# A decoder layer on eight cores: the order of weight loads behind the first projection

## The chip, the cores and the metric

The kernel runs on the 8 cores of one Trainium2 chip. Each core has a TensorE (PE, matmuls), a VectorE (DVE), a ScalarE (ACT), a GpSimd (POOL) and a SyncE (SP), and 16 DMA engines that bring data from HBM. SP does no arithmetic here; it issues nearly all plain loads, in the order of its program. The engines run their own programs and meet at semaphores. The metric is the device time of the slowest core, in microseconds; the median of the runs is taken.

## What is computed

One decoder layer for 512 tokens of width 1024, in float32. The sequence is causal; each core computes the 64 tokens that are its own and whatever of the earlier tokens these need.

```python
ada = jax.nn.silu(c) @ w_ada[l] + b_ada[l]
sh1, sc1, g1, sh2, sc2, g2 = jnp.split(ada, 6, axis=-1)
h = _rmsnorm(x, norm1_g[l]) * (1.0 + sc1[:, None]) + sh1[:, None]
z = h @ w_in[l] + b_in[l]
mq, mk, mv, mo, mi, mf, aq, ak, av, iq, ik, iw = _split_cols(z)
...
hm = _headnorm(hm, out_norm_m[l]).astype(x.dtype) * jax.nn.sigmoid(mo)   # hm: mLSTM of mq, mk, mv
ha = _headnorm(ha, out_norm_a[l]).astype(x.dtype)                        # ha: top-k attention
y = jnp.concatenate([hm, ha], axis=-1) @ w_out[l]
x = x + g1[:, None] * y
h2 = _rmsnorm(x, norm2_g[l]) * (1.0 + sc2[:, None]) + sh2[:, None]
x = x + g2[:, None] * _peer(h2, w_peer_q[l], peer_sub_keys[l], peer_u[l], peer_v[l])
return _rmsnorm(x, final_g)
```

`_peer` picks 16 of 16384 single-neuron experts per token and head, fetches their rows and sums them up.

## The kernel before

All weights come from HBM once, each core reading all of them. The first part of the program, up to about 156 us, is a stream of weight loads with compute beside it; the second is 61 indirect gathers of whole expert rows (1 MiB each) and 6 of half rows, issued by GpSimd.

**First stage.** Loop over eight blocks `kb` of the model width. For each, VectorE computes two columns of the ada vectors by `ada_sum(n)` (L821: a product with `silu(c)` summed along the row, on one chunk of 128 x 1024), then scales `x` to `h`, and TensorE projects it with a block of `w_a` in split precision. Chunks come in pairs, `ada_load(q)` brings chunks 2q and 2q+1 (1 MiB). Pairs 0 to 7 belong to this loop. Pairs 8 to 11 hold the eight chunks of `g1` (`ada_sum(16)` to `ada_sum(23)`), which are used at scattered places behind it: chunks 16, 17 and 18 within the index scores, 19 between two rounds of `best_keys`, 20 behind the decay products, 21 to 23 late, ahead of the second half of `cat`. A pair has one of five slots, and `ada_load(q)` waits for `ada_used` of the slot's last use.

**Second stage.** TensorE multiplies the core's own `h` by eight blocks of `w_qo` (`own_queries(kb)`, `own_gates(kb)`, raw weights of 0.5 MiB in three slots) and all of `h` by eight blocks of `w_v` (`value_product(kb)`, L1228 to L1230). Its order is: own 0, 1, 2, value 0, 1, own 3, value 2, own 4, 5, value 3, own 6, value 4, own 7, `gate_columns`, value 5, 6, 7. The last matmul of `own_gates(kb)` counts `qo_done`. Value weights come two blocks at a time (`wv_load`, 0.5 MiB); ScalarE rounds each block (`value_high`, L594) and GpSimd or VectorE takes the rest (`value_low`, L500 and L949; this counts `wv_low`). VectorE meanwhile runs the top-k search on the scores (`best_keys`), `rows_ready`, then `zq`, the decay and the masked logits; ScalarE runs the conv taps and their silu between the `value_high` steps, in program order.

**Third stage.** `ada_sum(24)` to `ada_sum(27)` use the two `ada_wide` pairs (`block_pair_load(WIDE)` and `(WIDE + 2)`), and `ada_sum(26)` stands ahead of the mLSTM output. Then come the output projection with `wout` (`project`, behind the semaphore `wout_in` 64, so all four pieces), the second norm, the routing and the gathers.

**SP's program.** SP executes its loads strictly in order, and a wait ahead of one load holds back all behind it. The waits that the change touches:

```python
def ada_load(q):    # q >= 5: wait ada_used >= 2 * (q - 5) + 2
def wqo_load(kb):   # kb >= 3: wait qo_done >= kb - 2
def wv_load(i):     # i >= 2: wait wv_low >= 2 * (i - 2) + 2
def wout_load(k):   # k = 0: wait h_low and h_own >= 8;  k > 0: wait ada_used >= 2 * (6 + k) + 2
```

Behind the reordered list SP goes on with `block_pair_load(0)`, `(2)`, `block_load(4)`, `block_load(LATE)`, `wq_load(0)`, the first `ada_wide` pair, `ada_low` and the second `ada_wide` pair, which waits for `v_used` 6.

Of the kernel before, what the change touches and what calls it, by code (L numbers as in the profile page):

```python
# [88 lines left out]
def build_layer(nc, x_in, cols_in, rows_in, ada_in, w_a, w_qo, w_v, g2_in, wout_in, wq_in, keys_in, experts, out):  # L89
# [185 lines left out]
    with ctx:  # L275
        names = {}

        def S(name):

            if name not in names:  # L280
                names[name] = ctx.enter_context(nc.semaphore(name))
            return names[name]
# [11 lines left out]
        def ada_pair(q):  # L294
            slot = q % ADA_PAIRS
            return ada_raw[:, slot, :, :] if slot < ADA_RAW else ada_early[:, slot - ADA_RAW, :, :]
# [6 lines left out]
        def block_pair(m):  # L303
            if m < 4:
                return ada_side[:, m:m + 2, :]
            if m >= RAW:
                return ada_side[:, m - RAW:m - RAW + 2, :]
            if m < WIDE:
                return ada_low[:, :, :]
            return ada_wide[:, (m - WIDE) // 2, :, :]  # L310

        def ada_block(m):

            if m in (4, LATE):
                return ada_side[:, 4, :] if m == 4 else ada_late[:, :]
            return block_pair(m - m % 2)[:, m % 2, :]
# [5 lines left out]
        def block_load_sem(m):  # L322
            return S(block_in[m][0])
# [16 lines left out]
        @block.sync  # L340
        def _(sp):
            for k in range(4):
                sp.dma_start(x[:, 2 * k:2 * k + 2, :], x_in[:, 2 * k:2 * k + 2, :]).then_inc(S(f"xq_in{k}"), 16)

            def ada_load(q):

                if q >= ADA_PAIRS:
                    sp.wait_ge(S("ada_used"), 2 * (q - ADA_PAIRS) + 2)
                sp.dma_start(ada_pair(q), ada_in[q]).then_inc(S(f"ada_in{q % ADA_PAIRS}"), 16)

            def block_load(m):

                rows = ada_in[(ADA_DVE + m) // 2].rearrange("p a d -> (p a) d")
                sp.dma_start(ada_block(m), rows[m % 2 * P:(m % 2 + 1) * P, :]).then_inc(block_load_sem(m), 16)

            def block_pair_load(m):

                sp.dma_start(block_pair(m), ada_in[(ADA_DVE + m) // 2]).then_inc(block_load_sem(m), 16)

            def wa_load(kb):  # L360
                if kb >= WA_SLOTS:
                    sp.wait_ge(S("wa_low"), kb - WA_SLOTS + 1)
                    sp.wait_ge(S("wa_own"), kb - WA_SLOTS + 1)
                sp.dma_start(wa_raw[:, kb % WA_SLOTS, :], w_a[kb]).then_inc(S(f"wa_in{kb % WA_SLOTS}"), 16)

            def wqo_load(kb):
                if kb >= WQO_SLOTS:
                    sp.wait_ge(S("qo_done"), kb - WQO_SLOTS + 1)
                sp.dma_start(wqo_raw[:, kb % WQO_SLOTS, :], w_qo[kb]).then_inc(S(f"wqo_in{kb % WQO_SLOTS}"), 16)

            def wv_load(i):
                if i >= 2:

                    sp.wait_ge(S("wv_low"), 2 * (i - 2) + 2)
                sp.dma_start(wv_raw[:, 2 * (i % 2):2 * (i % 2) + 2, :], w_v[i]).then_inc(S(f"wv_in{i % 2}"), 16)

            def wout_load(k):

                if k == 0:
                    sp.wait_ge(S("h_low"), KB)  # L380
                    sp.wait_ge(S("h_own"), KB)
                else:
                    sp.wait_ge(S("ada_used"), 2 * (6 + k) + 2)
                sp.dma_start(wout[:, 2 * k:2 * k + 2, :], wout_in[:, 2 * k:2 * k + 2, :]).then_inc(S("wout_in"), 16)


            for k in range(KB):
                ada_load(k)
                wa_load(k)
            ada_load(8)  # L390
            wqo_load(0)
            wv_load(0)
            wqo_load(1)
            wqo_load(2)
            wv_load(1)
            ada_load(9)
            ada_load(10)
            ada_load(11)
            wout_load(0)
            wqo_load(3)  # L400
            wqo_load(4)
            wv_load(2)
            wout_load(1)
            wqo_load(5)
            wqo_load(6)
            wout_load(2)
            wv_load(3)
            wqo_load(7)
            wout_load(3)
            block_pair_load(0)  # L410
            block_pair_load(2)
            block_load(4)
            sp.wait_ge(S("qo_done"), 6)
            block_load(LATE)

            def wq_load(p):
                sp.dma_start(wq[:, p, :, :], wq_in[p]).then_inc(S(f"xq_in{p}"), 16)

            sp.wait_ge(S("v_used"), 2)
            wq_load(0)  # L420
            sp.wait_ge(S("v_used"), 4)
            block_pair_load(WIDE)
            sp.wait_ge(S("col_tr"), 1)
            block_pair_load(LOW)
            sp.wait_ge(S("v_used"), 6)
            block_pair_load(WIDE + 2)
            sp.wait_ge(S("v_done"), NT)
            wq_load(3)
            for side in range(2):
                sp.dma_start(keys[64 * side:64 * side + 64, :, :], keys_in[side]).then_inc(S("keys_in"), 16)  # L430
            for m in (0, 2):
                sp.wait_ge(S("ada_mm"), m + 2)
                block_pair_load(RAW + m)
            for p in (1, 2):
                sp.wait_ge(S("ada_used"), ADA_G1 + 5 + 2 * p)
                wq_load(p)

            def wg2_load(k):
                sp.dma_start(wg2[:, 2 * k:2 * k + 2, :], g2_in[:, 2 * k:2 * k + 2, :]).then_inc(S("end_in"), 16)


            for k in range(2):
                sp.wait_ge(S("proj_done"), k + 1)
                wg2_load(k)
            sp.wait_ge(S("proj_done"), 4)
            wg2_load(2)
            wg2_load(3)

            sp.wait_ge(S("x2_ready"), KB)
            sp.dma_start(row_end[:, :], rows_in[:, R_G2:R_END]).then_inc(S("end_in"), 16)  # L450
            sp.wait_ge(S("out_ready"), 1)
            sp.dma_start(out, y_gain[:, :]).then_inc(S("out_saved"), 16)
            sp.wait_ge(S("out_saved"), 16)
# [1270 lines left out]
```

## Time and profile before

| | us |
|---|---|
| median of 3 runs | 375.56 |
| lowest and highest of them | 374.39, 377.67 |
| the profiled execution, its own time | 376.68 |
| its span on the slowest core (core 2) | 374.5 |
| spans of the eight cores | 369.6 to 374.5 |
| busy: PE, DVE, ACT, POOL | 272.9, 243.5, 147.8, 105.8 |
| DMA: moved, mean rate over the span | 117.55 MB, 314 GB/s |

The profile is one execution, seen on core 2 unless a group says otherwise. Its parts used here: the page, the chain of waits (what each step on the way to the end was released by), timelines of one engine (start, duration, line, engine, operation, output<-inputs, and in brackets the idle time ahead of it and what ended it), and tables by stage, which give for each stretch the busy time of each engine, TensorE's granted clock (1.00 is full), the mean busy share of the 16 DMA engines and the rate. Shares slightly above 1 come from packets that are put into a stretch as a whole. SPq is SP's queue: its rows are the issue of a load and not its transfer.

### The profile page before, as it was taken

The page shows a single profiled execution, that of the slowest core. Times are in us where ns is not written, and L with a number is a line of the kernel's source. Part 1 is how long each engine was busy: PE and PEld are TensorE (multiplying, and loading weights), DVE is VectorE, ACT ScalarE, POOL GpSimd, SP SyncE. Part 2 cuts the span into 40 slices and gives each one's busy share as a digit, 9 for nine tenths or more (in the row PEclk, how much of TensorE's full clock was granted, in tenths as well). Part 3 has the DMA queues.
Part 4 walks back from the last instruction along what each step waited for, and adds up shares of the span by engine and source line. Part 5 has one row for each costly group of instructions (what it writes and reads, how often), then busy time and mean ns, then how long its engine had stood idle before and what let it go on. Part 6 is the DMA issues. An engine that isn't in the chain of part 4 may idle for free.

```text
span 374.5 us, 4452 instructions; the slowest of 8 cores (369.6 to 374.5 us)
## 1 busy us (share of the span) xinstructions
PE 272.9 (73%) x1488; PEld 169.1 (45%) x1488; DVE 243.5 (65%) x568; ACT 147.8 (39%) x372; POOL 105.8 (28%) x111
## 2 busy tenths in 40 slices
PE   6799899987998979996446876097662555657554
PEld 2666465666786746884233332063220332223232
DVE  2688896799799788884883446953439734333353
ACT  1732333794776522245252323332322522222233
POOL 2000000272683000176415344055332263340000
PEclk9999999998999999997858589779655585556996
DMA  7999999999999999699999999999999999999980
GB/s 169 314 340 332 337 335 327 340 329 349 294 312 340 318 341 320 245 275 298 336 330 334 332 340 332 340 333 333 326 331 338 336 317 338 328 340 334 325 285 33
DMA packets 18330, 117.55 MB, mean 314 GB/s; under 512 B 2178, under 2 KB 2178, under 8 KB 6530
## 3 DMA queue, kind: packets, MB, share of 16 engines
q0 software_dynamic: 9648, 67.11, 53.9%
q1 hardware_dynamic: 8514, 50.08, 40.9%
q8 instruction: 12, 0.20, 0.3%
q14 instruction: 10, 0.08, 0.1%
q10 hardware_dynamic: 146, 0.07, 0.1%
HBM read 117.00 MB, written 0.26 MB: 313 GB/s over the span
## 4 chain that ended last, share of the span: by engine, by line
DMA 56%; PE 20%; DVE 13%; issue 4%; ACT 3%; POOL 2%; SPq 1%; POOLq 0%; DVEq 0%; ACTq 0%
DMA ring<-in_experts,expert 19%; DMA ring_more<-in_experts,expert 8%; DMA ring<-in_experts,half_row 8%; DMA ada_wide<-in_ada 5%; PE bank L1593 5%; DMA ada_early<-in_ada 5%; DMA wa_raw<-in_w_a 4%; DMA ada_raw<-in_ada 4%; DMA wqo_raw<-in_w_qo 3%; PE bank L1228 2%; POOL ring L542 2%; PE bank L1229 1%; PE bank L1296 1%; PE bank L1230 1%; DVE ada_raw L821 1%
## 5 line engine op out<-in xcount | busy, mean ns | idle before, releaser
L1593 PE MATMUL bank<-ring,diag 128*64 128x256 f32 x352 | 68.1, 530 | 50.0 <-ACT diag L790 47.9
L1196 DVE CUSTOM_DVE_ANT_0 dot_junk<-ring,h_tok 128x1024 f32<-128x1024 f32 x44 | 53.4, 1224 | 59.3 <-DMA ring<-in_experts,expert 56.1
L1593 PEld LDWEIGHTS bank<-ring,diag 128*64 128x64 f32 x352 | 35.9, 187 | 86.3 <-issue 83.1
L542 POOL DMA_INDIRECT ring<-in_experts,expert x41 | 46.1, 1125 | 100.3 <-PE bank L1593 57.3
L1593 PE MATMUL bank<-ring_more,diag 128*64 128x256 f32 x160 | 32.4, 526 | 29.3 <-ACT diag L790 29.3
L786 ACT ACTIVATE gelu<-dots 128x1 f32<-128x1 f32 x64 | 12.9, 201 | 93.7 <-DVE dots L1196 93.5
L1196 DVE CUSTOM_DVE_ANT_0 dot_junk<-ring_more,h_tok 128x1024 f32<-128x1024 f32 x20 | 24.3, 1224 | 29.8 <-DMA ring_more<-in_experts,expert 29.6
L1593 PEld LDWEIGHTS bank<-ring_more,diag 128*64 128x64 f32 x160 | 15.8, 182 | 45.8 <-issue 44.3
L542 POOL DMA_INDIRECT ring_more<-in_experts,expert x20 | 22.2, 1109 | 36.7 <-PE bank L1593 34.9
L500 POOL TENSOR_TENSOR wv_lo<-wv_raw,wv_hi 128x512 fp32r<-128x512 f32 x5 | 7.2, 1452 | 76.1 <-DVE score L922 69.0
L790 ACT ACTIVATE diag<-half_sum,coef 128x64 f32<-128x64 f32 x64 | 22.3, 348 | 13.3 <-PE bank L1593 11.6
L1228 PE MATMUL bank<-hs,wa_hi 128*128 128x512 f32 x48 | 19.9, 416 | 0.9 <-DVE hs L878 0.9
L787 ACT ACTIVATE coef<-gelu,gate 128x1 f32<-128x1 f32 x64 | 18.8, 294 | 2.1
L1230 PE MATMUL bank<-hs,wa_hi 128*128 128x512 f32 x48 | 18.8, 391 | 0.0
L1229 PE MATMUL bank<-hs,wa_lo 128*128 128x512 f32 x48 | 18.7, 390 | 0.0
L1621 PE MATMUL bank<-wg,silu_rep 128*64 128x512 f32 x32 | 18.7, 682 | 0.0
L821 DVE CUSTOM_DVE_ANT_0 ada_early<-ada_early,silu_bc 128x1024 f32<-128x1024 f32 x12 | 14.4, 1221 | 5.0 <-DMA ada_early<-in_ada 4.6
L588 ACT ACTIVATE wa_hi<-wa_raw 128x768 fp32r<-128x768 f32 x8 | 6.8, 846 | 26.6 <-DMA wa_raw<-in_w_a 26.6
L479 POOL TENSOR_TENSOR taps<-taps 128x511 f32<-128x511 f32 (+2 forms) x12 | 14.5, 1212 | 5.6 <-DVEq L967 4.7
L821 DVE CUSTOM_DVE_ANT_0 ada_raw<-ada_raw,silu_bc 128x1024 f32<-128x1024 f32 x12 | 14.7, 1255 | 0.9 <-DMA ada_raw<-in_ada 0.7
L1228 PEld LDWEIGHTS bank<-hs,wa_hi 128*128 128x128 f32 x48 | 9.0, 187 | 11.0 <-DVE hs L878 8.0
L1228 PE MATMUL bank<-wv_hi,hs 128*128 128x512 f32 x32 | 14.0, 436 | 0.0
(300 smaller groups left out, 515.6 us busy)
## 6 DMA issues: line engine op xcount, KB each, us to landing
wa_raw<-in_w_a SPq DMA_DIRECT2D x8, 896.0 KB, 14.8
ada_raw<-in_ada SPq DMA_DIRECT2D x6, 1024.0 KB, 17.6
ada_early<-in_ada SPq DMA_DIRECT2D x6, 1024.0 KB, 19.6
wqo_raw<-in_w_qo SPq DMA_DIRECT2D x8, 512.0 KB, 14.3
wout<-in_wout SPq DMA_DIRECT2D x4, 1024.0 KB, 13.3
ada_side<-in_ada SPq DMA_DIRECT2D x4, 1024.0 KB, 16.2
wq<-in_wq SPq DMA_DIRECT2D x4, 1024.0 KB, 17.5
wg<-in_g SPq DMA_DIRECT2D x4, 1024.0 KB
```

Source lines behind the costliest of these rows:

```text
L479: ins = pool.tensor_tensor(acc, acc, taps[:, c % 2, back, 0:T - back], ALU.add)
L542: pool.indirect_dma_start(out=ring_slot(n), out_offset=None, in_=experts, in_offset=bass.IndirectOffsetOnAxis(ap=expert[:, pair, k:k + 1], ...
L786: own.do(A(gelu[:, n:n + 1], dots[:, n:n + 1], ACT.Gelu))
L787: own.do(A(coef[:, n:n + 1], gelu[:, n:n + 1], ACT.Copy, scale=gate[:, pair, k:k + 1]))
L790: A(diag[:, n % 2, :], half_sum[:, 0:OWN], ACT.Copy, scale=coef[:, n:n + 1]).then_inc(S("diag"), 1)
L821: V.tensor_tensor_reduce(out=chunk, in0=chunk, in1=silu_bc[:, :], scale=1.0, scalar=0.0, op0=ALU.mult, op1=ALU.add, accum_out=ada_acc[:, n ...
L1196: V.tensor_tensor_reduce(out=dot_junk[:, n % 2, :], in0=ring_slot(n)[:, 0:D], in1=h2_tok[:, :], scale=1.0, scalar=0.0, op0=ALU.mult, op1=A ...
L1228: mm(dst, a_hi, b_hi, start=start, stop=False, skip_group_check=True)
L1229: mm(dst, a_lo, b_hi, start=False, stop=False, skip_group_check=True)
L1230: return mm(dst, a_hi, b_lo, start=False, stop=stop, skip_group_check=True)
L1593: ins = mm(y_bank[k][below(half), 0:D // 4], diag[:, n % 2, :], v[:, c], start=(n == 0), stop=(n == SLOTS - 1))
L1621: ins = mm(end_bank[0][below(k), :], silu_rep[:, kb, :], wg2[:, kb, c], start=(kb == 0), stop=False)
```

## The change

Only SP's list of loads behind the first stage is written in another order. Ada pair 9 goes ahead of query blocks 1 and 2 and of value pair 1; value pair 1 goes ahead of query block 2; pair 10 stays ahead of query block 3; pair 11 goes behind query block 5; `wout` piece 0 goes behind query block 6, and the other three pieces to the end. No load, wait condition, slot or instruction of another engine changes.

```diff
             wqo_load(0)
             wv_load(0)
+            ada_load(9)
             wqo_load(1)
+            wv_load(1)
             wqo_load(2)
-            wv_load(1)
-            ada_load(9)
             ada_load(10)
-            ada_load(11)
-            wout_load(0)
             wqo_load(3)
             wqo_load(4)
             wv_load(2)
+            wqo_load(5)
+            ada_load(11)
+            wqo_load(6)
+            wout_load(0)
+            wqo_load(7)
+            wv_load(3)
             wout_load(1)
-            wqo_load(5)
-            wqo_load(6)
             wout_load(2)
-            wv_load(3)
-            wqo_load(7)
             wout_load(3)
```

SP's queue before, from value pair 0 to the release of query block 3 (`ada_early` and `ada_raw` are the slots of the ada pairs; in brackets the semaphores waited for):

```order
L375 DMA wv_raw<-in_w_v 128x1024
L369 DMA wqo_raw<-in_w_qo 128x1024 x2
L375 DMA wv_raw<-in_w_v 128x1024
L349 DMA ada_early<-in_ada 128x2048 [waits ada_used]
L349 DMA ada_raw<-in_ada 128x2048 [waits ada_used] x2
L384 DMA wout<-in_wout 128x2048 [waits h_own,h_low]
L369 DMA wqo_raw<-in_w_qo 128x1024 [waits qo_done] x2
```

And the same place after:

```order
L375 DMA wv_raw<-in_w_v 128x1024
L349 DMA ada_early<-in_ada 128x2048 [waits ada_used]
L369 DMA wqo_raw<-in_w_qo 128x1024
L375 DMA wv_raw<-in_w_v 128x1024
L369 DMA wqo_raw<-in_w_qo 128x1024
L349 DMA ada_raw<-in_ada 128x2048 [waits ada_used]
L369 DMA wqo_raw<-in_w_qo 128x1024 [waits qo_done] x2
```

Pair 9 (`ada_early`) is now the second row; one `ada_raw` pair and the first `wout` piece no longer stand ahead of the query block that waits for `qo_done`.

The rest of the list before, from value pair 2 to the `ada_side` pairs:

```order
L375 DMA wv_raw<-in_w_v 128x1024 [waits wv_low]
L384 DMA wout<-in_wout 128x2048 [waits ada_used]
L369 DMA wqo_raw<-in_w_qo 128x1024 [waits qo_done] x2
L384 DMA wout<-in_wout 128x2048 [waits ada_used]
L375 DMA wv_raw<-in_w_v 128x1024 [waits wv_low]
L369 DMA wqo_raw<-in_w_qo 128x1024 [waits qo_done]
L384 DMA wout<-in_wout 128x2048 [waits ada_used]
```

And after:

```order
L375 DMA wv_raw<-in_w_v 128x1024 [waits wv_low]
L369 DMA wqo_raw<-in_w_qo 128x1024 [waits qo_done]
L349 DMA ada_raw<-in_ada 128x2048 [waits ada_used]
L369 DMA wqo_raw<-in_w_qo 128x1024 [waits qo_done]
L384 DMA wout<-in_wout 128x2048 [waits h_own,h_low]
L369 DMA wqo_raw<-in_w_qo 128x1024 [waits qo_done]
L375 DMA wv_raw<-in_w_v 128x1024 [waits wv_low]
L384 DMA wout<-in_wout 128x2048 [waits ada_used] x3
```

The query blocks (`wqo_raw`) move up, each with its own wait on TensorE, and three `wout` pieces stand together at the end.

## Rows read from the trace of the kernel before

**Rows 1.** The page: the span, and the rate in 40 equal slices of it.
```profile
span 374.5 us, 4452 instructions; the slowest of 8 cores (369.6 to 374.5 us)
...
GB/s 169 314 340 332 337 335 327 340 329 349 294 312 340 318 341 320 245 275 298 336 330 334 332 340 332 340 333 333 326 331 338 336 317 338 328 340 334 325 285 33
```

**Rows 2.** The chain of waits: start us, duration us, what.
```profile
73.03 13.10 DMA wqo_raw<-in_w_qo
...
108.85 20.11 DMA ada_wide<-in_ada
...
156.36 1.13 POOL ring L542
```

**Rows 3.** Table by stage: length, busy PE, PEld, DVE, ACT, POOL, PEclk, DMA share, GB/s.
```profile
84.00:106.00 22.00, 19.83 (x113) 15.51 (x114) 19.01 (x34) 14.14 (x25) 11.69 (x10) 0.92 1.01 319
106.00:129.00 23.00, 21.79 (x171) 16.60 (x171) 20.24 (x41) 15.11 (x32) 8.36 (x10) 1.00 1.00 329
```

**Rows 4.** Timeline of SP's queue.
```profile
53.30 4.90 SPq L349 DMA_DIRECT2D ada_raw<-in_ada  x2
63.72 0.33 SPq L384 DMA_DIRECT2D wout<-in_wout  x1
73.03 2.81 SPq L369 DMA_DIRECT2D wqo_raw<-in_w_qo  x2
...
78.07 10.16 SPq L369 DMA_DIRECT2D wqo_raw<-in_w_qo  x2
```

**Rows 5.** Timeline of TensorE around query blocks 2 and 3.
```profile
72.92 1.12 PE L1359 MATMUL bank<-score,half_sum 128*128 128x512 f32 x2
...
75.40 1.11 PE L1296 MATMUL bank<-h_own,wqo_raw 128*128 128x68 f32 x8
...
77.02 0.50 PE L1228 MATMUL bank<-wv_hi,hs 128*128 128x512 f32 x1
...
82.44 0.40 PE L1230 MATMUL bank<-wv_lo,hs 128*128 128x512 f32 x1
86.17 1.11 PE L1296 MATMUL bank<-h_own,wqo_raw 128*128 128x68 f32 x8 [3.34 <-DMA wqo_raw<-in_w_qo]
```

**Rows 6.** Timeline of VectorE, its steps behind idle time and two more.
```profile
74.82 1.22 DVE L821 CUSTOM_DVE_ANT_0 ada_early<-ada_early,silu_bc 128x1024 f32<-128x1024 f32 x1 [2.23 <-DMA ada_early<-in_ada]
...
75.97 0.68 DVE L930 SCALAR_TENSOR_TENSOR score<-bank,causal 128x512 f32<-128x512 f32 x1
...
97.95 1.42 DVE L949 TENSOR_TENSOR wv_lo<-wv_raw,wv_hi 128x512 fp32r<-128x512 f32 x1 [1.73 <-ACT wv_hi L594]
...
108.46 0.43 DVE L973 TENSOR_TENSOR zq<-bank,cols 128x272 f32<-128x272 f32 x1
...
129.09 1.23 DVE L821 CUSTOM_DVE_ANT_0 ada_wide<-ada_wide,silu_bc 128x1024 f32<-128x1024 f32 x1 [1.95 <-DMA ada_wide<-in_ada]
```

**Rows 7.** Timeline of ScalarE, `value_high(4)`.
```profile
89.70 0.63 ACT L594 ACTIVATE wv_hi<-wv_raw 128x512 fp32r<-128x512 f32 x1 [4.81 <-DMA wv_raw<-in_w_v]
```

**Rows 8.** Table by stage of core 0, columns as in rows 3.
```profile
92.00:93.00 1.00, 1.00 (x4) 0.72 (x4) 0.96 (x3) 1.00 (x3) 0.94 (x1) 0.50 0.36 147
93.00:94.00 1.00, 1.00 (x4) 0.81 (x3) 0.71 (x2) 1.00 (x2) 0.00 (x0) 0.50 0.56 156
```

**Rows 9.** Timeline of SP's queue on core 0, query block 6.
```profile
90.81 0.33 SPq L369 DMA_DIRECT2D wqo_raw<-in_w_qo  x1
```

**Rows 10.** Tile `wqo_raw` on core 0, issue of query block 5 and its landing.
```profile
L369 SPq DMA_DIRECT2D wqo_raw<-in_w_qo x1: 440/440/440, 78.4 to 78.4; - x1
...
DMA to landing us min/median/max: 16.7/16.7/16.7
```

**Rows 11.** Timeline of VectorE on core 0, `ada_sum(18)` and `ada_sum(26)`.
```profile
76.34 2.28 DVE L821 CUSTOM_DVE_ANT_0 ada_early<-ada_early,silu_bc 128x1024 f32<-128x1024 f32 x1 [2.53 <-DMA ada_early<-in_ada]
...
129.86 1.23 DVE L821 CUSTOM_DVE_ANT_0 ada_wide<-ada_wide,silu_bc 128x1024 f32<-128x1024 f32 x1 [1.03 <-DMA ada_wide<-in_ada]
```

**Rows 12.** Tile `ada_raw`, landing of pair 10, issued at 53.30.
```profile
DMA to landing us min/median/max: 24.9/24.9/24.9
```

## What the change should do to the time, and why

> **What bounds the kernel now.** I read the page first. Its row of GB/s [rows 1] says that the core's DMA engines move 312 to 349 GB/s from the second slice to the sixteenth (with one slice at 294), so everything up to about 150 us is one long stream of weights that hardly pauses; at 340 GB/s a piece of 1 MiB takes 3.1 us. The chain of waits [rows 2] then says which loads the rest hangs on: the fourth query weight block, and later the second `ada_wide` pair, issued at 108.85 and landed at 128.96. From there to the first expert gather at 156.36 the chain is compute only; after it come the gathers, which this change doesn't touch. The table by stage [rows 3] shows a DMA share of 1.01 and 1.00 from 84 to 129 us, at 319 and 329 GB/s. So at the `ada_wide` landing the kernel is held by the stream, and not by the order in which SP got there: the load had stood 20.11 us in the queue.
>
> SP's timeline [rows 4] shows how full the queue is. SP gives out pairs 10 and 11 by 58.2, sits until 63.72 for `wout` piece 0 (needs the last `h`), and until 73.03 for query block 3 (needs `qo_done` 1). That block lands at 86.13 [rows 2], behind two ada pairs and a `wout` piece. TensorE is done with its value products at 82.84 and idles 3.34 us for it [rows 5]. VectorE's timeline [rows 6] has three idles that matter: 2.23 us for pair 9 (`ada_sum(18)`), 1.73 us for `wv_hi` block 5, and 1.95 us for the `ada_wide` pair at 129.09. ScalarE's row [rows 7] says why `wv_hi` is late: it sat 4.81 us until 89.70 for value weights, with the conv taps queued behind that wait.
>
> **The change part by part.** The program of the other engines is untouched, and SP issues the same set of loads; before `block_pair_load(0)` the same bytes have gone out either way.
>
> Pair 9 goes ahead of 1.5 MiB (query blocks 1 and 2, value pair 1): 1.5 x 3.1 = 4.7 us sooner, 74.8 becomes about 70.1. VectorE gets to `ada_sum(18)` at 74.82 - 2.23 = 72.59 and no longer waits. The next step needs TensorE's sum, which ends at 74.04 [rows 5]; it stood at 75.97 [rows 6]. Gain on VectorE: 1.9 us. The price: query blocks 1 and 2 and value pair 1 land up to 1 MiB (3.1 us) later. Block 2 is then the last before pair 10, whose landing is 53.30 + 24.9 = 78.2 [rows 4, 12]; so it is in at about 78.2 - 3.1 = 75.1, and TensorE wants it at 75.40 [rows 5]. Cost nothing, with only 0.3 us to spare; if that is gone, it is paid by TensorE, which has 3 us of slack just behind.
>
> Pair 11 and `wout` 0 leave the place ahead of query block 3. SP reaches that block early and waits for `qo_done` 1 as before, at 73.03. It is now behind 2 MiB less: 86.13 - 6.2 = 79.9 if the stream keeps up. TensorE wants it at 82.84. So its idle of 3.34 us goes, and with it the stretch at the low clock (mean 0.92 from 84 to 106 [rows 3]). From TensorE's own rows a block of queries and gates takes 77.02 - 75.40 = 1.6 us and a value product (82.84 - 77.02)/2 = 2.9 us. This gives `qo_done` 4 at 84.4 (before: 87.9, since SP's second block behind 78.07 ends at 88.23 [rows 4]), `qo_done` 5 at 88.9, and blocks 6 and 7 wanted at 93.4 and 97.9.
>
> Value pair 2 needs no more time than query block 4, so `value_high(4)` no longer holds ScalarE until 89.70. The taps behind it move by nearly 5 us, and `wv_hi` 5 is there when VectorE comes. Gain there: 1.7 us. VectorE's chain is 1.9 + 1.7 = 3.6 us earlier at its next places, and would be ready for `ada_sum(26)` at 129.09 - 1.95 - 3.6 = 123.5 [rows 6].
>
> There the gain meets the stream. `ada_sum(26)` needs the `ada_wide` pair, and this has the same 38 MiB ahead of and with it in either order. As long as the queue isn't empty it lands at 128.96 as before, and VectorE just waits 1.95 + 3.6 = 5.5 us for it in place of 1.95. **Term of the sum: 0 of the 3.6 us arrives.**
>
> What is left is whether the queue empties. Before, SP had pairs 10, 11 and three `wout` pieces as ballast between its waits; now query blocks, each released by TensorE, are given out one at a time. Core 0 shows the price of a late release [rows 8 to 10]: query block 5, issued at 78.4, lands 16.7 us later at 95.1; the next issue comes at 90.81, 4.3 us ahead of that, and the DMA share falls to 0.36 and 0.56 in 92 to 94. That is about 1.4 us lost with the edges, so an issue must come about 5.7 us before the landing of what is ahead. With that margin on core 2: block 3 at 73.0 against 78.2 loses 0.5 us and lands at 80.3; block 4 (about 75.4) loses 0.7; value pair 2 about 0.3; block 5 and pair 11 follow at once and fill to 89; block 6 at 84.4 against 89.2 loses 0.9; block 7 at 88.9 loses nothing, and behind it SP has 6 MiB without a wait on TensorE. Sum: up to 2.4 us of thin queue, the upper bound. The lower one is no loss, and core 0 speaks for it: it was 76.34 - 74.82 = 1.5 us behind core 2 at `ada_sum(18)`, lost those 1.4 us of DMA time, and was only 129.86 - 129.09 = 0.8 us behind at `ada_wide` [rows 6, 11]. The last engine sets a landing, and it seems to catch up when others pause. On the other side the slow stretch from 84 to 106 (319 GB/s [rows 3]) may recover: 22 us x (1 - 319/340) = 1.4 us, as SP now fills the queue from 89 on. I set +0.8 against -0.8: **0**.
>
> A rule weighed here: the Trainium skill, DMA: Bandwidth & Descriptors (Specifications), gives about 0.6 us to the first byte of a load that SP issues. By it the thin queue would cost some 2 us less per release than core 0's rows make it, so nothing in all, and the sum would be -0.8 from the recovered stretch. Core 0 goes from issue at 90.81 to a full share only after 94, so here the row is taken.
>
> Pair 10 keeps its landing of 78.2 and is used after 110; pair 11 and `wout` 1 to 3 are used behind 134, far behind their new landings before 105. Cost nothing, hidden by the whole of the middle stage.
>
> **Sum.** The profiled execution took 376.68 us, its span 374.5 [rows 1]; it is 1.1 above the median of 375.56. 0 on either gives 375.5.
>
> **The rivals.**
> *A, the stream isn't the limit and VectorE's gain arrives.* Then 375.56 - 3.6 = 371.9. For it: VectorE is late by just this much, and core 0 waited little for its pair. Against it: share 1.00 and a load that stood 20 us in the queue. Chance 0.10.
> *B, the ballast is missed (the other side).* Each late release empties the queue and nothing catches up: +2.4 gives 378.0. It passes 1% (3.8 us) if query block 3 itself lands after 84.2, since every later release then slips by the same 1.4 us; this takes a landing of 11 us from issue in a nearly empty queue. Chance 0.17.
> *C, the slow stretch is recovered in full and no release is late.* -1.4 to -2, about 373.8. Chance 0.13.
> *D, nothing is seen* (my forecast, gains eaten by a longer wait, 374.5 to 376.6): 0.60.
>
> **Numbers.** 1% is about what a measurement of this kernel can tell from no change. A lies just at -1% and is split, B has a small part beyond +1%: faster 0.08, same 0.86, slower 0.06. The range leaves out A's centre and B's tail: 372.5 to 378.3. The likeliest case's own is 374.5 to 376.6.
>
> **What would show it.** In the changed profile: no wait of TensorE for query block 3 and no low clock near 88; VectorE's waits for pair 9 and for `wv_hi` gone; its `zq` step 3 to 4 us earlier than 108.5; but a wait of 4 to 6 us before `ada_sum(26)`, or split with `ada_sum(24)`, with the landing at 129 plus or minus 1, and the first gather near 156. The prediction is wrong if the landing moves by over 2 us, if DMA shares under 0.8 last over 3 us between 74 and 92, or if the gather moves while the landing doesn't.

## The result, and the profile after

The changed kernel takes 377.84 us (median of 20 runs, 375.66 to 385.04) against 375.96 us for the kernel before (median of 20, 374.39 to 382.37). The ratio is 1.0046, with a 95% interval of 1.0028 to 1.0064: slower by 0.3 to 0.6%, about 1.7 us. Some executions of either kernel are longer by some per cent, with a lower granted clock on the cores of one die, and the ratios, here and below, leave them out. The forecast was no change, 375.5 us. The time measured lies inside the range, at the place of rival B.

The profiled execution took 375.66 us, 2.2 below the kernel's own median: it is the shortest of the 20. Its slowest core is 0; the rows below are those of core 2 where rows of before are of core 2, so that the same core is compared.

The page, answering to [rows 1], with the granted clock in tenths above the rate:

```profile
span 373.5 us, 4452 instructions; the slowest of 8 cores (369.7 to 373.5 us)
...
PEclk9999999999987999995889699769955585555899
...
GB/s 164 316 338 336 335 332 340 325 256 304 347 328 328 343 308 326 329 258 297 337 338 324 329 340 325 335 331 337 327 341 325 332 338 335 332 328 333 327 320 45
```

A slice is 9.3 us. The ninth and tenth (75 to 93 us) show 256 and 304 GB/s, where before they had 329 and 349. The table by stage on core 2, answering to [rows 3] in its last two rows (columns as there):

```profile
74.00:92.00 18.00, 18.00 (x103) 13.45 (x101) 16.26 (x31) 17.67 (x27) 11.51 (x13) 1.00 0.94 288
...
84.00:106.00 22.00, 21.94 (x131) 17.00 (x130) 20.41 (x35) 16.48 (x28) 12.43 (x10) 1.00 1.01 321
106.00:129.00 23.00, 20.60 (x136) 15.23 (x134) 18.64 (x40) 12.53 (x26) 7.87 (x10) 0.78 0.99 343
```

The same first stretch of the kernel before, core 2:

```profile
74.00:92.00 18.00, 14.66 (x72) 11.06 (x71) 15.82 (x30) 13.00 (x20) 10.29 (x12) 0.91 0.99 338
```

From 74 to 92 TensorE is busy all the time at the full clock (14.66 us at 0.91 before), and the stream carries 288 GB/s in place of 338. From 106 to 129 it is the other way round: the clock is 0.78 in place of 1.00.

SP's timeline on core 2, answering to [rows 4]:

```profile
54.55 2.65 SPq L349 DMA_DIRECT2D ada_raw<-in_ada  x1
74.26 2.81 SPq L369 DMA_DIRECT2D wqo_raw<-in_w_qo  x2
78.44 0.33 SPq L375 DMA_DIRECT2D wv_raw<-in_w_v  x1
78.81 0.43 SPq L369 DMA_DIRECT2D wqo_raw<-in_w_qo  x1
79.28 0.43 SPq L349 DMA_DIRECT2D ada_raw<-in_ada  x1
85.53 0.33 SPq L369 DMA_DIRECT2D wqo_raw<-in_w_qo  x1
...
89.92 0.33 SPq L369 DMA_DIRECT2D wqo_raw<-in_w_qo  x1
...
104.90 0.33 SPq L358 DMA_DIRECT2D ada_wide<-in_ada  x1
```

Between 57 and 74 us SP gives out nothing, and then query blocks one by one. The five issues of query blocks from 74 to 90 on this core have this landing time:

```profile
DMA to landing us min/median/max: 5.3/5.9/7.3
```

Before, a block stood 13.10 us [rows 2] or 16.7 us [rows 10] in a full queue. At the 340 GB/s that the prediction goes by, 0.5 MiB takes about 1.5 us, so 5.3 to 7.3 us says that little stood ahead of them. The second `ada_wide` pair has 24.3 us from issue, so it lands at 104.90 + 24.3 = 129.2, against 128.96.

TensorE on core 2, around query block 3 and around the decay attention's product of keys with queries (L1414), answering to [rows 5]:

```profile
83.90 1.00 PE L1296 MATMUL bank<-h_own,wqo_raw 128*128 128x68 f32 x8
...
110.89 1.13 PE L1389 MATMUL bank<-ia,qa 64*128 64x512 f32 x4
114.42 7.06 PE L1414 MATMUL bank<-qc,zk 128*128 128x64 f32 x32 [2.40 <-issue]
...
123.27 1.65 PE L1389 MATMUL bank<-ia,qa 64*128 64x512 f32 x4
```

And in the kernel before, core 2:

```profile
114.52 1.13 PE L1389 MATMUL bank<-ia,qa 64*128 64x512 f32 x4
115.98 3.76 PE L1414 MATMUL bank<-qc,zk 128*128 128x64 f32 x32 [0.34 <-issue]
...
121.68 1.13 PE L1389 MATMUL bank<-ia,qa 64*128 64x512 f32 x4 [0.75 <-DVE s_neg L996]
```

The 3.34 us wait for block 3 is gone, and TensorE is 3.63 us earlier at its first logits (110.89 for 114.52). Then it stands 2.40 us, and its 32 products take 7.06 us in place of 3.76. At the second logits it is 1.59 us *later* than before. The stage table over those microseconds, core 2 after:

```profile
112.00:116.00 4.00, 1.60 (x10) 1.61 (x8) 3.83 (x8) 2.07 (x3) 1.71 (x3) 0.77 1.03 362
116.00:120.00 4.00, 4.00 (x21) 4.00 (x20) 3.54 (x11) 3.40 (x8) 0.42 (x1) 0.50 0.99 329
120.00:124.00 4.00, 4.00 (x25) 2.39 (x27) 1.40 (x3) 0.94 (x4) 0.00 (x0) 0.50 1.02 342
```

The granted clock is 0.50, its lower level, for the whole of 116 to 124. The Trainium skill, TensorE: Matmul & The Clock Gate ("What's actually happening"), has the gate let through either half of the pulses or all of them, 1.2 or 2.4 GHz; the trace agrees, 0.50 here and 1.00 in the same place before (115.98 to 119.74 us, where the products took 3.76 us).

What TensorE stood for are the convolved queries `qc`. GpSimd sums them up (L493) and ScalarE writes them (L683). Both engines after, core 2:

```profile
95.58 11.95 POOL L479 TENSOR_TENSOR taps<-taps 128x511 f32<-128x511 f32 x9 [6.83 <-DVEq L967]
...
111.53 2.33 POOL L493 TENSOR_TENSOR qtap<-qtap 128x256 f32<-128x256 f32 x3
...
113.90 0.42 ACT L683 ACTIVATE qc<-qtap 128x256 f32<-128x256 f32 x1 [4.84 <-POOL qtap L493]
```

And before:

```profile
96.36 11.62 POOL L479 TENSOR_TENSOR taps<-taps 128x511 f32<-128x511 f32 x9 [4.66 <-DVEq L967]
...
113.07 2.37 POOL L493 TENSOR_TENSOR qtap<-qtap 128x256 f32<-128x256 f32 x3
...
115.47 0.42 ACT L683 ACTIVATE qc<-qtap 128x256 f32<-128x256 f32 x1 [3.52 <-POOL qtap L493]
```

TensorE's row names no releaser ("issue"), but it starts at 114.42, 0.10 us after `qc` ends at 114.32, and so on every core of this profile. The conv of the queries ends at 113.9 in place of 115.4: GpSimd is 1.5 us earlier, TensorE 3.6, and the difference is the gap. Both moves are larger on the other cores. Over the eight cores TensorE is done with what stands ahead of L1414 6.1 us earlier (117.03 to 110.91), while GpSimd's conv ends 2.9 us earlier (115.34 to 112.41).

VectorE after, core 2, answering to [rows 6]:

```profile
75.31 0.69 DVE L930 SCALAR_TENSOR_TENSOR score<-bank,causal 128x512 f32<-128x512 f32 x1 [0.35 <-PE bank L1359]
...
106.51 0.43 DVE L973 TENSOR_TENSOR zq<-bank,cols 128x272 f32<-128x272 f32 x1
...
124.95 0.69 DVE L994 CUSTOM_DVE_ANT_0 prob<-bank,score 128x512 f32<-128x512 f32 x1 [2.75 <-PE bank L1389]
...
129.34 1.22 DVE L821 CUSTOM_DVE_ANT_0 ada_wide<-ada_wide,silu_bc 128x1024 f32<-128x1024 f32 x1
```

`zq` is 1.95 us earlier, the waits for pair 9 and `wv_hi` block 5 are gone, but 2.75 us go to waiting for the logits that TensorE made at its low clock. `ada_sum(26)` comes at 129.34 without a marked wait, 0.13 behind the landing.

One core of one execution is a thin basis. The next table averages the same places over the eight cores of each profile: the start of `zq`, of L1414 (with the idle time ahead of it and its duration), of `ada_sum(26)` (with its wait for `ada_wide`), the landing of the second `ada_wide` pair and the first expert gather, all in us, and the GB/s of 74 to 92 us. The first two rows are from one chip (the first chip below), the others from the chips of the experiments.

| kernel | `zq` | L1414 start, idle, length | `ada_sum(26)`, wait | landing | gather | GB/s |
|---|---|---|---|---|---|---|
| before | 108.20 | 117.07, 0.04, 3.79 | 128.42, 0.95 | 128.13 | 155.90 | 327 |
| after | 105.05 | 112.96, 2.05, 6.20 | 128.35, 1.18 | 128.22 | 155.76 | 297 |
| e4_before | 106.53 | 114.96, 0.05, 3.78 | 125.75, 0.14 | 125.30 | 153.99 | 325 |
| e0_after | 103.83 | 111.75, 1.41, 5.07 | 126.42, 1.67 | 126.30 | 154.16 | 300 |
| e2_thick | 103.71 | 111.74, 1.98, 5.43 | 126.09, 0.99 | 125.21 | 154.03 | 329 |
| e1_fill | 104.13 | 112.09, 0.89, 3.89 | 127.01, 3.15 | 126.86 | 155.58 | 290 |
| e3_thick_fill | 103.60 | 111.66, 0.93, 4.04 | 125.31, 2.02 | 125.16 | 153.19 | 324 |
| e8_front | 106.06 | 115.79, 0.00, 3.79 | 126.27, 0.22 | 125.42 | 154.10 | 324 |
| e5_fill_hm | 103.42 | 111.33, 2.37, 6.20 | 126.21, 0.81 | 125.62 | 155.04 | 307 |
| e6_fill_both | 103.84 | 111.75, 1.07, 4.30 | 126.99, 2.63 | 126.86 | 155.57 | 298 |
| e7_thick_fill_both | 103.30 | 111.46, 1.22, 4.18 | 125.38, 1.97 | 125.25 | 153.33 | 324 |
| e9_back | 105.21 | 113.12, 2.12, 5.81 | 127.09, 0.20 | 125.83 | 155.42 | 297 |
| e10_before_wq_later | 106.27 | 115.06, 0.02, 3.78 | 125.67, 0.00 | 122.24 | 154.01 | 329 |
| e11_thick_fill_wq_later | 103.80 | 111.78, 0.99, 4.31 | 123.90, 0.00 | 122.00 | 152.37 | 321 |

Two losses can be seen here: a thin stream from 74 to 92 (about 298 GB/s for 325), and TensorE's gap near 112 with the low clock behind it. The experiments ask which of them costs the 1.7 us. The verdicts go by the ratios of the timed runs; the table says where the time went in one execution of each. That execution is not always a typical one: it was 0.9 and 1.0 us shorter than its kernel's median in e0_after and e2_thick, and 1.6, 1.1 and 2.2 us longer in e9_back, e10_before_wq_later and e11_thick_fill_wq_later.

### The profile page after: what moved, and what is told of

It reads as the page before. It is cut to its first block, busy times and chain, and to the rows that moved or that the text cites. A ratio compares the mean times of both kernels' runs of the same rounds, so it can differ in the third digit from the quotient of the medians.

```text
span 373.5 us, 4452 instructions; the slowest of 8 cores (369.7 to 373.5 us)
## 1 busy us (share of the span) xinstructions
PE 271.9 (73%) x1488; PEld 171.0 (46%) x1488; DVE 244.3 (65%) x568; ACT 147.4 (39%) x372; POOL 105.9 (28%) x111
## 4 chain that ended last, share of the span: by engine, by line
DMA 45%; PE 28%; DVE 11%; issue 7%; ACT 5%; POOL 2%; SPq 1%; POOLq 0%; another core or an unknown queue 0%; DVEq 0%; ACTq 0%
DMA ring<-in_experts,expert 15%; DMA ring<-in_experts,half_row 8%; DMA ring_more<-in_experts,expert 8%; DMA ada_wide<-in_ada 6%; DMA ada_early<-in_ada 5%; PE bank L1593 5%; DMA ada_raw<-in_ada 4%; PE bank L1228 4%; PE bank L1229 3%; PE bank L1230 3%; PE bank L1551 2%; PE bank L1296 2%; ACT L786 1%; PE bank L1303 1%; DVE ada_raw L821 1%
## 5 line engine op out<-in xcount | busy, mean ns | idle before, releaser
L1593 PE MATMUL bank<-ring,diag 128*64 128x256 f32 x352 | 62.4, 490 | 48.8 <-ACT diag L790 45.7
L542 POOL DMA_INDIRECT ring<-in_experts,expert x41 | 47.6, 1162 | 97.2 <-PE bank L1593 49.8
L1593 PEld LDWEIGHTS bank<-ring,diag 128*64 128x64 f32 x352 | 33.2, 172 | 81.1 <-issue 77.2
L542 POOL DMA_INDIRECT ring_more<-in_experts,expert x20 | 20.6, 1028 | 41.4 <-PE bank L1593 33.1
L1621 PE MATMUL bank<-wg,silu_rep 128*64 128x512 f32 x32 | 17.8, 653 | 0.0
L479 POOL TENSOR_TENSOR taps<-taps 128x511 f32<-128x511 f32 (+2 forms) x12 | 14.8, 1237 | 7.8 <-DVEq L967 6.8
L1551 PE MATMUL bank<-h2d,wq 128*128 128x128 f32 x96 | 14.0, 315 | 0.0
```

The source lines that it names most:

```text
L542: pool.indirect_dma_start(out=ring_slot(n), out_offset=None, in_=experts, in_offset=bass.IndirectOffsetOnAxis(ap=expert[:, pair, k:k + 1], ...
L1551: ins = mm(query_bank[p % 2][:, h * P:(h + 1) * P], wq[:, p, kb, h * P:(h + 1) * P], h2d[:, kb, :, :].rearrange("p a t -> p (a t)"), start ...
L1593: ins = mm(y_bank[k][below(half), 0:D // 4], diag[:, n % 2, :], v[:, c], start=(n == 0), stop=(n == SLOTS - 1))
L1621: ins = mm(end_bank[0][below(k), :], silu_rep[:, kb, :], wg2[:, kb, c], start=(kb == 0), stop=False)
```

## Experiments

All were timed in five rounds against the kernel before on the same chip, whose median was 370.94, 371.22 and 370.82 us in the three groups (e0 to e3, e4 to e7, e8 to e11). In the diffs "-" is the changed kernel unless said otherwise.

### The changed kernel and the kernel before once more

> The changed kernel once more, beside the three variants on one chip. Measured before: 1.0046 of the kernel before. Two theories of that 0.46% (about 1.75 us). S, the stream: the queue of loads is thin from 74 to 92 us, and the second ada_wide pair lands later by what the DMA engines miss there. C, TensorE's gap: its value products now end near 111 but the conv queries still come near 114, so TensorE idles 1.1 to 2.4 us ahead of the product of keys and queries (0 to 0.34 before), that product runs at a granted clock of 0.50 and takes 4.7 to 7.1 us (3.8 before), and what follows on TensorE is late. Both expect here 1.003 to 1.006, and in the profile the gap and the long product again.

Measured: 372.22 against 370.94 us, ratio 1.0047 (1.0022 to 1.0072). The loss is there on another chip in the same size.

> The kernel before once more, for a trace of it from the same chip as the three variants beside it: 0.998 to 1.002 of before. A third theory is now in play beside S (thin queue) and C (TensorE's gap near 112 us), call it W: VectorE reaches the wait for ada_wide earlier, so TensorE runs out of work and idles about 3 us ahead of the transposes of hm (1.2 us before); the granted clock falls to 0.50 near 130, and the attention values and projections behind it, which are on the chain to the first gather, take 1.6 us longer (3.3 us in place of 1.75). W expects here a gap near 1 us, a full clock from 128 to 140 and about 27.5 us from ada_sum(26) to the first gather on every core.

Measured: ratio 1.0010 (0.9985 to 1.0034), from a second build of the same program. With no change at all a ratio can come out this far from 1, so 1.0012 or 0.9986 below, whose intervals hold 1 too, show no change. The profile has TensorE at the full clock from 128 to 140 on every core, as expected; but it has no idle time ahead of the transposes of `hm`, where near 1 us was expected, and 28.2 us on average from `ada_sum(26)` to the gather, where 27.5 was.

### Ballast back, gap filled, and both

Ballast: one ada pair and two `wout` pieces ahead of or between the query blocks that wait for TensorE, the rest of the changed order kept.

```
 ada_load(10)
+ada_load(11)
 wqo_load(3)
 ...
 wqo_load(5)
-ada_load(11)
-wqo_load(6)
 wout_load(0)
+wqo_load(6)
+wout_load(1)
 wqo_load(7)
 wv_load(3)
-wout_load(1)
```

> The changed order with ballast kept in the queue: pair 11 stays ahead of query block 3, wout piece 0 stands behind query block 5 and piece 1 behind query block 6; pair 9, value pair 1 and the query blocks stay as early as the change has them otherwise. An issue then comes at least 6 us ahead of the landing of what stands before it. S expects the DMA rate of 74 to 93 us back at 330 GB/s or more, ada_wide 1.5 to 2 us earlier and 0.998 to 1.001 of before. C expects no change against the changed kernel, since TensorE's gap near 112 stays: 1.003 to 1.006.

Fill: two products that nobody reads, in TensorE's program ahead of its wait for the conv of the queries.

```
 logits(0)
+for _ in range(2):
+    mm(bank[7][:, 0:256], ones[:, :], qa[:, 0:4, :].rearrange("p h t -> p (h t)"), start=True, stop=True)
 keys_with_queries()
```

> The changed kernel with two idle-time matmuls (256 columns each, about 0.9 us each, result unused) ahead of TensorE's wait for the conv queries, and nothing else. C expects the idle to shrink below 1 us, the product of keys and queries back at 3.8 us with a clock of 1.00 from 112 to 124, and the time 1.5 to 2.5 us below the changed kernel: 0.998 to 1.001 of before. S expects the product back at 3.8 us too but no time from it, since VectorE then waits longer for ada_wide: 1.003 to 1.006.

> Both at once. If only one of the theories holds, this gives what its own variant gives (0.998 to 1.001). If both costs are real and one hides behind the other, only this one is faster than before: S and C together 0.993 to 0.998, first gather near 154 us in place of 156.

Measured, with the changed kernel as the fourth corner:

| | stream thin | ballast |
|---|---|---|
| gap open | e0_after 1.0047 (1.0022 to 1.0072) | e2_thick 1.0029 (1.0011 to 1.0046) |
| gap filled | e1_fill 1.0054 (1.0032 to 1.0075) | e3_thick_fill 0.9993 (0.9967 to 1.0018) |

The two products took 1.13 us together and not about 0.9 us each, so 0.89 of the 2.05 or 1.41 us of idle time was left. Filling the gap alone gains nothing. The ballast alone may take back a third of the loss, but the intervals overlap. Both take back all of it, and the interval of both lies clear of those of the changed kernel and of e1_fill; the 0.993 to 0.998 that was expected of them is missed. The profiles say why neither is enough alone. The ballast did its work on the stream, here core 2 of the run:

```profile
74.00:92.00 18.00, 17.81 (x97) 13.58 (x97) 16.77 (x31) 16.30 (x25) 8.83 (x9) 1.00 1.01 334
```

The pair lands at 125.21 on average, as in the kernel before (125.30). But on five of the eight cores VectorE isn't there. Core 3 of the same run:

```profile
122.58 0.69 DVE L994 CUSTOM_DVE_ANT_0 prob<-bank,score 128x512 f32<-128x512 f32 x1 [3.03 <-PE bank L1389]
...
126.93 1.23 DVE L821 CUSTOM_DVE_ANT_0 ada_wide<-ada_wide,silu_bc 128x1024 f32<-128x1024 f32 x1
```

It had stood 3.03 us for TensorE's slow logits and came 1.9 us behind the landing of 124.98. The run has its own comparison: on cores 2, 4 and 7 the 32 products took 3.76 us in spite of the gap, VectorE stood 2.5 to 3.0 us for the pair, and the first gather came 27.4 to 27.6 us behind the landing. On the other five they took 6.0 to 6.9 us, nobody waited for the pair, and the gather came 28.8 to 30.3 us behind it. In this one execution the low clock costs 1.2 us or more once the stream is mended. In e1_fill TensorE kept its clock, as core 0 shows:

```profile
116.00:120.00 4.00, 3.10 (x35) 1.29 (x38) 3.90 (x10) 2.47 (x6) 0.00 (x0) 1.00 1.02 344
```

There VectorE is early and stands for the late stream instead, 3.15 us on average. Core 7 of that run, VectorE:

```profile
128.18 1.23 DVE L821 CUSTOM_DVE_ANT_0 ada_wide<-ada_wide,silu_bc 128x1024 f32<-128x1024 f32 x1 [3.26 <-DMA ada_wide<-in_ada]
```

And TensorE of the same core, which in turn stands for VectorE ahead of the transposes of `hm`:

```profile
131.63 0.69 PE L1492 MATMUL bank<-ident,hm 128*128 128x128 f32 x2 [3.52 <-DVE hm L1041]
```

With both, VectorE is ahead of a landing that is itself 1.7 us sooner than in e1, and waits for it 2.02 us on average. Core 2 of e3_thick_fill has its 32 products at the upper level:

```profile
108.72 1.13 PE L1389 MATMUL bank<-ia,qa 64*128 64x512 f32 x4
109.77 1.13 PE L1468 MATMUL bank<-qa,ones 128*128 128x256 f32 x4
110.74 3.68 PE L1414 MATMUL bank<-qc,zk 128*128 128x64 f32 x32
```

(The records of L1468 show the two added products as four passes.) The gain over the kernel before is small all the same. The 3.6 us that VectorE gains mostly end at that landing, as the forecast has it: `ada_sum(26)` comes 0.4 us sooner than in e4_before, the gather 0.8 us, and the ratio of 0.9993 can't tell this from nothing.

### TensorE's idle time near 129 us

In e0 and e1 a third place showed: where TensorE stands long ahead of the transposes of `hm`, the clock is low behind it. Core 6 of e0_after, TensorE:

```profile
129.34 0.56 PE L1490 MATMUL bank<-ident,hm 128*128 128x128 f32 x2 [2.95 <-DVE hm L1041]
129.69 3.51 PE L1402 MATMUL bank<-misc,prob_t 128*128 128x64 f32 x16
```

Core 7 of the same run, where it stood for 0.97 us only:

```profile
130.15 0.44 PE L1490 MATMUL bank<-ident,hm 128*128 128x128 f32 x2 [0.97 <-DVE hm L1041]
130.42 1.90 PE L1402 MATMUL bank<-misc,prob_t 128*128 128x64 f32 x16
```

In that run six cores had clock 1.00 in 128 to 140. Five of them needed 27.3 us from `ada_sum(26)` to the first gather and one 27.9; cores 2 and 6, at 0.72, needed 28.6 and 29.0. So some 0.7 to 1.7 us hang on it on the cores that it strikes. Two dummies there ("fill_hm"):

```
 ada_product(4, 8)
+for _ in range(2):
+    mm(bank[1][:, 0:256], ones[:, :], qa[:, 0:4, :].rearrange("p h t -> p (h t)"), start=True, stop=True)
 pe.wait_ge(S("hm_ready"), 1)
```

> The changed kernel with two idle-time matmuls (256 columns each, result unused) ahead of TensorE's wait for hm, nothing else. W expects the clock to stay at 1.00 from 128 to 140, no core above 28 us from ada_sum(26) to the first gather, and the time 0.5 to 1.5 us below the changed kernel: 1.000 to 1.004 of before. S and C expect 1.003 to 1.006.

> The changed kernel with idle-time matmuls at both places. C with W: near or below 1.000 of before. If W alone counts, the same as with the second place alone (1.000 to 1.004). If S counts most, 1.003 or above.

> The order with ballast (pair 11 ahead of query block 3, wout pieces 0 and 1 behind query blocks 5 and 6) and idle-time matmuls at both places. All three theories together expect it to be the fastest: the run with one place gave 0.9993; 0.994 to 0.998 here. If W is wrong it stays at 0.999.

Measured: e5 1.0030 (1.0000 to 1.0059), e6 with both fills 1.0021 (0.9996 to 1.0046), e7 with both and the ballast 0.9990 (0.9962 to 1.0018). Against 1.0047, 1.0054 and 0.9993 without this fill, each interval overlaps its partner's, and with the ballast there is nothing at all, where 0.994 to 0.998 was expected. The average idle time there did fall (e1 2.71 us, e6 1.42), but in e6 the way from `ada_sum(26)` to the gather is 28.58 us as in e1 (28.57). The fill has a price of its own, which the expectations left out. In e5 seven cores had no idle time left there: TensorE came to `hm` when it was ready. On core 2 VectorE has `hm` ready at 128.11; without the added products (L1489) TensorE could have begun the transposes at about 128.84, and it began them at 129.81:

```profile
127.69 0.42 DVE L1041 TENSOR_TENSOR hm<-num,hrs 128x256 f32<-128x256 f32 x1
...
128.84 1.13 PE L1489 MATMUL bank<-qa,ones 128*128 128x256 f32 x4
129.81 0.38 PE L1492 MATMUL bank<-ident,hm 128*128 128x128 f32 x2
```

Four such cores of e5 needed 28.9 us to the gather; in e8_front, without the fill, six such cores needed 27.9. The experiment is inconclusive: the low clock behind this wait costs what the cores of one run show, but it isn't shown that it adds to the kernel's time, and this filling is no remedy. The idle time is longest in e1, where VectorE itself waits longest for the pair.

### The two halves of the change

Front half alone, "-" is the kernel before:

```
 wv_load(0)
+ada_load(9)
 wqo_load(1)
-wqo_load(2)
 wv_load(1)
-ada_load(9)
+wqo_load(2)
```

> The first half of the change alone: pair 9 and value pair 1 sooner, but pair 11 and the wout pieces where they stood before. S expects the rate of 74 to 92 us as before (about 325 GB/s), no pair late, and no loss: 0.998 to 1.002. C and W expect none either, as TensorE still waits 3.3 us for query block 3 and so has no gap near 112 us. VectorE's step zq about 2 us earlier.

Back half alone: the diff of the change without these lines.

> The second half alone: pair 11 and the wout pieces later, the front of the list as before. S expects the thin queue again: about 300 GB/s from 74 to 92, ada_wide 1 us later on the mean of the cores, 1.003 to 1.006. If the loss came from the earlier VectorE of the first half, this would be at 1.000.

Measured: e8 1.0012 (0.9995 to 1.0028), e9 1.0043 (1.0025 to 1.0061). All of the loss is in the back half, where ballast is taken from between the query blocks; e9 has 297 GB/s from 74 to 92, the gap of 2.12 us and a gather 1.4 us later than e4_before (155.42 for 153.99; on two chips whose kernel before differs by 0.4 us in the median, and the profiled execution of e9 was its longest). Here the gap isn't hidden beneath the stream: the landing is 0.5 us later than in e4_before, but `ada_sum(26)` 1.3 us, and five of the eight cores reach it 1.3 to 3.1 us behind the landing. The front half has neither, and gains nothing either. VectorE's step behind the wait for pair 9 (L930) comes 2.25 us earlier on average (72.55 for 74.80), but `zq` only 0.47 (106.06 for 106.53): the gain is lost at `wv_hi`, which the old order still makes late. Over the eight cores the wait there grows from 1.50 to 2.49 us, and the step behind it comes at 96.09 for 96.10. VectorE on core 5, where it grows most, first of e4_before, then of e8_front:

```profile
96.71 1.42 DVE L949 TENSOR_TENSOR wv_lo<-wv_raw,wv_hi 128x512 fp32r<-128x512 f32 x1 [1.73 <-ACT wv_hi L594]
```

```profile
96.18 1.42 DVE L949 TENSOR_TENSOR wv_lo<-wv_raw,wv_hi 128x512 fp32r<-128x512 f32 x1 [4.12 <-ACT wv_hi L594]
```

### Is it the stream that sets the landing?

Query weights `wq` 0 (1 MiB), which are needed late, go behind the second `ada_wide` pair, first in the kernel before ("-" is the kernel before), then in e3_thick_fill:

```
-sp.wait_ge(S("v_used"), 2)
-wq_load(0)
 sp.wait_ge(S("v_used"), 4)
 ...
 block_pair_load(WIDE + 2)
+wq_load(0)
```

> The kernel before with the first wq load (1 MiB) behind the second ada_wide pair, nothing else. If that landing is set by the bytes ahead of it, it comes 3 us sooner. VectorE waits there only 0.1 to 1 us on the mean of the cores, so the gain is small: 0.997 to 1.000. If the landing is set by when the load is issued, it doesn't move.

> The order with ballast, the idle-time matmuls ahead of the conv queries, and the first wq load behind the second ada_wide pair. With the landing 3 us sooner, VectorE's 3.6 us can arrive for the first time: it waits 2 us on the mean with ballast and one fill, so 1.5 to 2 us come through and the gap of TensorE ahead of hm closes. 0.993 to 0.997 of before, first gather 1.5 us or more earlier than with ballast and fill alone. If the stream were not the limit there, 0.999 as without the move.

Measured: e10 0.9986 (0.9966 to 1.0006), e11 **0.9947 (0.9927 to 0.9967)**, 369.05 against 370.82 us, from six executions where the others have 12 or 13. 1 MiB less ahead of the pair brings its landing from 125.30 to 122.24, 3.1 us, the price of 1 MiB in the stream, while its issue stays where it was (108.30 on average, for 108.18). In the kernel before this is worth next to nothing, since VectorE waited only 0.14 us there. With VectorE ahead, the stream full and TensorE fed it becomes a gain (the interval ends where that of e3_thick_fill, 0.9967 to 1.0018, begins): no core waits for the pair any more, and the gather comes at 152.37, 1.6 us sooner than in e4_before. Core 2 of e11, where 101.36 + 20.2 = 121.6 is the landing:

```profile
101.36 0.33 SPq L358 DMA_DIRECT2D ada_wide<-in_ada  x1
101.73 6.01 SPq L417 DMA_DIRECT2D wq<-in_wq  x2
```

```profile
123.92 1.23 DVE L820 CUSTOM_DVE_ANT_0 ada_wide<-ada_wide,silu_bc 128x1024 f32<-128x1024 f32 x1
```

This version beats both kernels. It takes a part of the changed order's gain on VectorE, which the changed kernel itself never cashes.

## Why the prediction was wrong, point by point

**Front half: right in what it gives locally.** The wait for pair 9 is gone, query block 2 still came in time, and the step behind it is 2.25 us earlier in e8_front and 2.87 in the changed kernel (76.72 to 73.85 on average), where 1.9 was forecast.

**Query block 3 ahead of TensorE's need: right.** On core 2 TensorE starts on block 3 at 83.90 with no wait, and the clock is 1.00 from 84 to 106. The block was issued at 74.26 and landed at most 7.3 us later, where the forecast had it in at 79.9 to 80.3.

**Thin queue: the step that failed.** "I set +0.8 against -0.8: 0." The mechanism, its place and its bound of 2.4 us were in the text; a third of the bound was taken, and cancelled by an equal gain from the slow stretch. Measured over eight cores, the rate from 74 to 92 is 298 GB/s on average in the six kernels without the ballast, in place of 325: (325 - 298) x 18 us is 0.49 MB, or 1.5 us of stream. On the chips of the experiments the landing of `ada_wide` averages 126.30 us in e0, 126.86 in e1, 125.62 in e5, 126.86 in e6 and 125.83 in e9, and 125.2 to 125.4 where the queue was kept full (e2, e3, e4, e7, e8): 1.0 us later, where the sum had 0. The sign that the prediction had set for this, a DMA share under 0.8 for over 3 us, was not met: on core 2 only two of the eighteen windows of 1 us are that low (0.35 in 78:79 and 0.72 in 80:81). The 0 rested on core 0's catching up by 0.7 us in one execution, one core of eight, and on the hope that the slow stretch from 84 to 106 recovers. Over eight cores that stretch carries 317 GB/s for 308 on the first chip, where the landing indeed came no later (128.22 for 128.13), but 322 for 327 in e0_after and e4_before, where it came 1.0 us later. So the recovery is seen in one pair of profiles and not in the other. The Trainium skill, DMA: Bandwidth & Descriptors (Specifications), gives about 0.6 us to the first byte, from which the prediction worked out that a late release would cost nothing. The measured rate speaks against that reading, as core 0's rows had. The "2 us less per release" there is also more than the 0.3 to 0.9 us that the prediction itself charged for any release.

**"VectorE just waits 1.95 + 3.6 = 5.5 us for it in place of 1.95": the second step that failed.** The first part holds, that VectorE's chain is 3.6 us earlier: `zq` is 3.15 us earlier (108.20 to 105.05). ScalarE's taps behind `value_high(4)` were forecast to move by nearly 5 us and moved by 3.7 on core 2 (L620, from 90.24 to 86.55), and `wv_hi` 5 was there in time. But the wait grew from 0.95 to 1.18 us only, over eight cores. The rest was spent standing for TensorE's logits. Here the sum has no term at all: it carries TensorE's gain forward as harmless and never holds it against GpSimd. GpSimd's nine sums of taps (L479) start when VectorE signals that its rows are ready (L967) and not with ScalarE's steps, so they moved by 2.4 us on average (0.8 on core 2), while TensorE was over 6 us earlier. The gap near 112 and the low clock behind it follow: 2.05 us of idle time and 6.20 us for 3.79. While the stream is late and VectorE early, the gap is hidden beneath it (e1_fill); once the stream is mended it costs 1.3 us by the medians (e2_thick 371.76, e3_thick_fill 370.43), though those two intervals overlap.

**The stream sets the landing, and the gain ends there: right, with a limit.** e10 and e11 show it from both sides, so rival A falls: with the bytes ahead of the pair unchanged no order is measurably faster than before, and with 1 MiB less one is. But the wait of 1.95 us from which the forecast started is core 2's. Over eight cores the kernel before waits 0.95 us on the first chip and 0.14 on the second, where VectorE is on average 0.5 us behind the landing, so in that kernel the landing is nearly the bound and not always the bound.

**Rival B came true in size** (377.84 for its 378.0), though by less stream than it asked for: 1.0 us of landing and not 2.4, and with TensorE's gap, which no rival had, so the near hit is partly luck. How the 1.0 us becomes a loss of 0.46 to 0.47%, 1.7 us, isn't settled. The profiles do not show it at the first gather, which comes at 154.16 in e0_after and 153.99 in e4_before, and at 155.76 for 155.90 on the first chip; the profiled executions of the changed kernel were short ones. The low clock of single cores near 129 is a candidate that e5 to e7 did not confirm.

## What to carry to other kernels

Between loads that an engine must release, keep loads whose own waits are long over: they look like the ones to move back, since nobody needs them soon, but here they were what kept the queue full while the released ones came late. A gain on one engine is to be followed to every engine that it meets later; here TensorE came 6.1 us earlier to data that GpSimd made 2.9 us earlier, and paid for the gap twice, once in idle time and once in clock. Where a full stream sets a landing, only fewer bytes ahead of it moved that landing (the issue of the pair was 4.7 us earlier in e0_after than in e4_before and its landing 1.0 us later), and this paid only once the engine that waits was ahead of it. And products that fill an idle gap are harmless only on the cores where the gap is there.

## What the runs showed of the hardware

An idle time of 2.40 us ahead of a stage was followed by the clock's lower level (0.50 in 116:120 and in 120:124 on core 2), so 32 small products took 7.06 us for 3.76. Over the eight cores 2.05 us idle cost 2.41 us more on top (6.20 for 3.79). This isn't certain on each core: in e2_thick core 4 stood 2.27 us and still made the products in 3.76 us. With dummies in front, 0.9 us idle were left and the same products took 3.89 and 4.04 us on average. A stage that starts earlier can so end later, which I had not looked for.

Where loads of 0.5 MiB were given out one by one they landed sooner after their issue, 5.3 to 7.3 us on core 2 in place of 13.10, and the stream carried less: 298 GB/s over 18 us in place of 325.
